# First layer's experts in 64-row two-expert passes, and the depthwise convolution on one engine

### What is the reference?

```python
DEPTH, D_MODEL, CONV_CH, CONV_W = 2, 1024, 512, 31
N_EXPERTS, N_GROUPS, TOP_K, D_EXPERT = 16, 4, 2, 512

def conformer_conv(u, l, P):                      # one of three branches of the mixer
    a, gt = jnp.split(u, 2, axis=-1)
    y = a * jax.nn.sigmoid(gt)
    y = depthwise_conv(y, P['conv_w'][l], P['conv_b'][l])      # 31 taps, 512 channels
    y = jax.nn.silu(layer_norm(y, P['conv_ln_g'][l], P['conv_ln_b'][l]))
    return y @ P['conv_w_o'][l]

def moe(h, l, P):
    t = h.reshape(-1, d)
    s = jax.nn.sigmoid((t @ P['router_w']).astype(jnp.float32))
    ...                                           # best group of 4 experts, top 2 in it, weights w
    out = jnp.zeros_like(t)
    for e in range(N_EXPERTS):
        he = jax.nn.silu(t @ wg[e]) * (t @ wu[e])             # 1024 -> 512
        out = out + combine[:, e:e + 1] * (he @ wd[e])        # 512 -> 1024
    return out.reshape(b, n, d)

for l in range(DEPTH):
    last = l == DEPTH - 1
    # six adaLN rows from w_mod for latent and for context tokens
    x = x + g1 * mix(...)                         # MLA attention, convolution, GQA attention, gated merge
    if not last: xc = xc + cg1 * mix(...)
    x = x + g2 * moe(h2, l, P)
    if not last: xc = xc + cg2 * moe(hc2, l, P)
return x
```

### What does the change do?

The first layer's experts go pair by pair, in passes. A pass has up to 64 rows of each expert of a pair, and the two multiply in the two halves of the array's columns, as in the second layer. A pair needs as many passes as its fuller expert has blocks of 64 rows, at least one; its six slabs are loaded once and kept for all of them. All six slabs now belong to one pair, so the next pair's gate, up and down slabs are loaded as the last pass has read each. Gathered rows and outputs have one buffer, and ScalarE's queue stores the outputs. The first four slabs of the second layer are queued behind the last pair's. The convolution's chunk 3 moves to VectorE, with no terms and no GpSimd additions. GpSimd clears its part of `y_d`, now 16 blocks of 128 rows and not 8, after the modulation rows instead of before them.

```diff
-MSLOT = (4, 5, 1, 2, 3, 0)
-CAP = (P, P // 2)
+CAP = P // 2
+MAXPASS = NT * P // CAP
+NPAIRS = NE // 2
+SLABS = (((4, 5), (2, 3), (0, 1)), ((4, 5), (3, 0), (1, 2)))
...
@@ sync: weights of the first layer's experts
-                with sp.Fori(1, pairs) as q:
-                    for u in range(2):
-                        e = sp.value_load(ni[0:1, bass.ds(2 * q + u, 1)], min_val=0, max_val=NE - 1)
-                        for kind, slot, w in load_item(u, bass.ds(e, 1)):
-
-                            if kind < 2:
-                                sp.wait_ge(m["gu"], 4 * q + (2 * u - 4 + kind + 1))
-                            else:
-                                sp.wait_ge(m["y"], 4 * q + (2 * u - 4 + 2))
-                            load_expert(sp, l, slot, kind, w)
-                        store_item(sp, l, m, u, 2 * q + (u - 2))
...
+                for p in range(1, NPAIRS):
+                    done = sp.value_load(ni[0:1, p:p + 1], min_val=1, max_val=2 * ITEMS)
+                    for kind, (sig, v) in enumerate(((m["gu"], done), (m["gu"], done + 1), (m["y"], done + 1))):
+                        sp.wait_ge(sig, v)
+                        for u in range(2):
+                            load_expert(sp, l, SLABS[l][kind][u], kind, weights[kind][2 * p + u:2 * p + u + 1])
+                done = sp.value_load(ni[0:1, NPAIRS:NPAIRS + 1], min_val=1, max_val=2 * ITEMS)
+                for n in range(4):
+                    if n % 2 == 0:
+                        sp.wait_ge(m["gu" if n == 0 else "y"], done + 1)
+                    load_slab(l + 1, n)
...
@@ tensor: the first layer's experts
-                with pe.Fori(0, rounds) as q:
-                    gate_up(1, q, 1, 16 * q + 16)
-                    outputs(0, q, 0, 16 * q + 16)
-                    gather_T(16 * q + 32, 0)
-                    hidden_T(1, q, 1)
-                    gate_up(0, q, 2, 16 * q + 32)
-                    outputs(1, q, 1, 16 * q + 16)
-                    gather_T(16 * q + 32, 1)
-                    hidden_T(0, q, 2)
...
+                def strips(out, lhs, slots, cols, n):
+                    for k in range(n):
+                        for v in range(2):
+                            mm = pe.matmul(out[v * CAP:(v + 1) * CAP, :], lhs[:, k, v * CAP:(v + 1) * CAP], cols(slab[slots[v]], k),
+                                           start=k == 0, stop=k == n - 1)
+                    return mm
...
+                with pe.Fori(0, count) as u:
+                    loaded = pe.value_load(passes[0:1, bass.ds(u, 1)], min_val=16, max_val=16 * NPAIRS)
+                    pe.wait_ge(m["xtA"], u + 1)
+                    pe.wait_ge(m["xtD"], u + 1)
+                    for kind, B in enumerate((G, UP)):
+                        for v in range(2):
+                            pe.wait_ge(m_in[l][SLABS[l][kind][v]], loaded)
+                        strips(B, xgT[:, 0], SLABS[l][kind], lambda sl, k: sl[:, k, :], KC).then_inc(m["gu"], 1)
+                    gather_T(u + 1, 0)
+                    pe.wait_ge(m["h"], u + 1)
                     for k in range(4):
-                        mm = pe.transpose(HT_[:, k * P:(k + 1) * P], hh[:, u, k * P:(k + 1) * P], ident)
+                        mm = pe.transpose(HT_[k // 2][:, k % 2 * P:(k % 2 + 1) * P], hh[:, k * P:(k + 1) * P], ident)
                     mm.then_inc(m["ht"], 1)
...
+                    gather_T(u + 1, 1)
+                    pe.wait_ge(m["htA"], u + 1)
+                    pe.wait_ge(m["htD"], u + 1)
+                    for v in range(2):
+                        pe.wait_ge(m_in[l][SLABS[l][2][v]], loaded)
+                    for hf, free in enumerate(("yA", "yD")):
+                        pe.wait_ge(m[free], u + 1)
+                        strips(Y[hf], hhT, SLABS[l][2], lambda sl, k: sl[:].rearrange("p (k j) n -> p k (j n)", k=4)[:, k, hf * HALF:(hf + 1) * HALF],
+                               4).then_inc(m["y"], 1)
...
@@ scalar and gpsimd: chunk 3 of the convolution
-                def conv_terms(taps):
...
-                        act.activation(term(w)[:, 0:T // LT, :], ypad[:, 3, 0:T // LT, w:w + SEQ], ACT.Copy,
-                                       scale=convc[:, 3, w:w + 1]).then_inc(s["term"], 1)
...
-                for w in range(1, CW):
-                    pool.wait_ge(s["term"], w)
-                    pool.wait_ge(pool_step, l * (CW - 1) + w)
-                    ins = pool.tensor_tensor(acc, acc, term(w)[:, 0:n, :], ALU.add)
-                    ins.then_inc(pool_step if w < CW - 1 else s["cvd"], 1)
...
@@ vector: the convolution
                 for w in range(CW):
-                    for c in range(3):
+                    for c in range(4):
                         src = ypad[:, c, 0:ns, w:w + SEQ]
...
@@ gpsimd: clearing y_d
-                    pool.memset(normg[:], 0.0).then_inc(s_zset, 1)
-                    pool.wait_ge(s_zset, 2)
-                    rows = y_d[NE * P:ITEMS * P, :].rearrange("(i p) d -> p i d", p=P)
-                    pool.dma_start(rows, normg[:].unsqueeze(1).to_broadcast([P, ITEMS - NE, D])).then_inc(s_zero, 16)
                     for i in range(HEADP, HEADP + 2):
                         bias(i)
                     for i in range(HEADP, DEPTH * NPAIR):
...
                         if i + 2 < DEPTH * NPAIR:
                             bias(i + 2)
+                    pool.memset(normg[:], 0.0).then_inc(s_zset, 1)
+                    pool.wait_ge(s_zset, 2)
+                    rows = y_d[NPAIRS * P:ITEMS * P, :].rearrange("(i p) d -> p i d", p=P)
+                    pool.dma_start(rows, normg[:].unsqueeze(1).to_broadcast([P, ITEMS - NPAIRS, D])).then_inc(s_zero, 16)
```

More of the change, by code:

```diff
@@ L148, in backbone @@
         zT = sb("zT", o, [4, NT * P])
[L149 removed]
+        o += 2048
         o_tm = sb("o_tm", o, [NT, H * VD])
@@ L160, in backbone @@
         tmp3 = sb("tmp3", o, [1536])
+        passes = sb("passes", o, [ITEMS], I32)
         biasq = sb("biasq", o, [2, QUAD])
@@ L223, in backbone @@
         yg2 = sb("yg2", 16384 + 4096 + 8 * PADW, [2, D])
-        chosen = [(xg[:, t % 2, :], yg[:, t % 2, :]) if t < 2 else (xg2[:, t % 2, :], yg2[:, t % 2, :]) for t in range(NT)]
+        chosen = [(xg[:], yg[:]), (xg1[:], yg1[:]), (xg2[:, 0, :], yg2[:, 0, :]), (xg2[:, 1, :], yg2[:, 1, :])]
         ropt = sb("ropt", m0 + 4 * W_CQKV + 1024 + 2048 + 2048 + 256, [4, 256])
@@ L849, in _, with gather_T @@
                 m = M[l]
[L850 to L858, removed]
+                G, UP, HT_ = ps[2], ps[3], (ps[6], ps[1])
+                X, Y = (ps[4], ps[5]), (ps[7], ps[0])
+                def gather_T(u, hf):
+                    pe.wait_ge(m["xg"], 16 * u + 16)
+                    for c in range(4):
+                        mm = pe.transpose(X[hf][:, c * P:(c + 1) * P], xg[:, (4 * hf + c) * P:(4 * hf + c + 1) * P], ident)
+                    mm.then_inc(m["xt"], 1)
                 for key in ((l, "router"), (l, "place"), (l, "h2", T - 1, 0), (l, "h2", T - 1, 1), (l, "h2", T - 2, 0), (l, "h2", T - 2, 1)):
@@ L864, in _ @@
                     bank.wait_read(pe, (l, "w", 1, t))
-                pe.wait_ge(s["ni"], 1)
[L866 to L878, removed]
@@ new lines, in _ @@
+                for hf in range(2):
+                    gather_T(0, hf)
+                pe.wait_ge(s["ni"], 1)
+                count = pe.value_load(ni[0:1, ITEMS:ITEMS + 1], min_val=NPAIRS, max_val=ITEMS)
+                with pe.Fori(0, count) as u:
[8 more added lines that the diff above has]
+                    pe.wait_ge(m["h"], u + 1)
@@ L1024, in _ @@
                     copy_of((l, "b4", t), gkv[:, t, :], pb((l, "b4", t))[:, 0:2 * GKV * GD])
-                conv_terms(range(17, 25))
                 for t in range(T):
@@ L1029, in _ @@
                 act.activation(cstat[:], cstat[:], ACT.Sqrt).then_inc(s["csq"], 1)
-                conv_terms(range(25, CW))
                 act.wait_ge(s["st"], 1)
@@ L1175, in _ @@
                 X0, HT_, Y0 = ps[4], ps[6], ps[7]
-                for name in ("sig", "htA", "yA"):
-                    act.sem_inc(m[name], 1)
-                for u in range(2):
-                    act.sem_inc(m_yo[l][u], 16)
-                act.wait_ge(s["ni"], 1)
-                rounds = act.value_load(ni[0:1, ITEMS + 4:ITEMS + 5], min_val=NE // 2 - 1, max_val=ITEMS // 2 - 1)
-                def tokens(u, q, c):
-                    act.wait_ge(m["xt"], 4 * q + (2 * c + 1))
-                    act.activation(xgT[:, u, 0:4, :], X0[:].rearrange("p (c n) -> p c n", c=4), ACT.Copy).then_inc(m["xtA"], 1)
@@ L1202, in _ @@
-                tokens(0, 0, 0)
-                gate(0, 0, 0)
-                tokens(1, 0, 1)
-                hidden(0, 0, 0)
-                with act.Fori(0, rounds) as q:
-                    gate(1, q, 1)
-                    output(0, q, 0)
-                    tokens(0, q, 2)
-                    hidden(1, q, 1)
-                    gate(0, q, 2)
-                    output(1, q, 1)
```

(141 more changed lines are left out.)

201 lines of the change are left out of this document (50 added, 151 removed).

### What did one profiled run look like?

The page is one execution under the profiler, slowest core; times in us unless marked ns, Lnnn a source line. Parts: engine busy times, 40 slices in busy tenths (PEclk is TensorE's granted clock), DMA queues, the critical chain, the costliest instruction groups (busy, mean ns, idle before and its releaser), DMA issues.

```text
span 1861.3 us, 17323 instructions
## 1 busy us (share of the span) xinstructions
PE 1650.6 (89%) x6317; PEld 862.2 (46%) x6317; DVE 620.3 (33%) x1486; ACT 365.9 (20%) x777; POOL 206.9 (11%) x256
## 2 busy tenths in 40 slices
PE   2599879799999999299999997798899998699897
PEld 0246434466744445244444443364467544434342
DVE  0219967355511114300000001686624212411111
ACT  1114122234500012001111111233324202000000
POOL 3008101231000001200000001154000000000000
PEclk9799989899999999599999999799758998799999
DMA  9222203998003074168998895632300048299996
GB/s 341 102 91 74 90 18 111 326 355 324 22 20 135 0 264 148 36 205 325 327 326 326 326 325 196 227 119 96 130 0 1 29 159 327 92 393 395 393 396 248
DMA packets 155682, 363.92 MB, mean 196 GB/s; under 512 B 7216, under 2 KB 11696, under 8 KB 155616
## 3 DMA queue, kind: packets, MB, share of 16 engines
q1 hardware_dynamic: 141936, 327.08, 48.2%
q0 software_dynamic: 11952, 30.70, 4.7%
q10 hardware_dynamic: 1728, 5.26, 0.7%
HBM read 347.17 MB, written 15.84 MB: 195 GB/s over the span
## 4 chain that ended last, share of the span: by engine, by line
PE 77%; DVE 12%; DMA 4%; issue 3%; POOL 2%; ACT 1%; SPq 0%; POOLq 0%; ACTq 0%; DVEq 0%
PE bank L586 37%; PE bank L877 12%; PE bank L788 9%; PE bank L894 6%; PE bank L580 5%; DVE cv L1418 5%; PE bank L567 2%; PE bank L781 2%; DMA slab<-in_w_mod 2%; POOL cv L1856 2%; PE bank L798 1%; DVE tmp L1463 1%; PE bank L739 1%; PE bank L857 1%; DMA biasq<-in_b_mod 1%
## 5 line engine op out<-in xcount | busy, mean ns | idle before, releaser
L586 PE MATMUL bank<-slab,hT 128*128 128x512 f32 (+2 forms) x1312 | 539.4, 570 | 4.6 <-ACT hT L929 3.1
L586 PEld LDWEIGHTS bank<-slab,hT 128*128 128x128 f32 x1312 | 251.0, 192 | 279.7 <-issue 270.1
L877 PE MATMUL bank<-slab,xgT 128*128 128x512 f32 x512 | 225.1, 598 | 8.6 <-DVE xgT L1752 5.0
L877 PEld LDWEIGHTS bank<-slab,xgT 128*128 128x128 f32 x512 | 96.6, 191 | 127.8 <-issue 123.6
L788 PE MATMUL bank<-slab,xgT 128*64 128x512 f32 x512 | 116.0, 608 | 16.9 <-issue 16.9
L586 PE MATMUL bank<-headT 64*128 64x512 f32 (+3 forms) x192 | 107.2, 646 | 20.2 <-ACT prob L1094 10.9
L1418 DVE SCALAR_TENSOR_TENSOR cv<-ypad,convc,cv 128x512 f32<-128x512 f32 (+1 forms) x180 | 124.1, 763 | 0.0
L894 PE MATMUL bank<-slab,hhT 128*128 128x512 f32 x256 | 112.6, 593 | 0.7 <-ACT hhT L1195 0.7
L1580 DVE TENSOR_TENSOR tmp<-bank,sgt 128x512 f32<-128x512 f32 x24 | 16.6, 692 | 220.8 <-ACT sgt L1117 220.8
L1757 DVE TENSOR_TENSOR hh<-bank,sg 128x512 f32<-128x512 f32 x16 | 11.1, 692 | 230.7 <-PE bank L877 230.7
L788 PEld LDWEIGHTS bank<-slab,xgT 128*64 128x64 f32 x512 | 40.7, 140 | 90.3 <-issue 90.3
(11 more groups left out here) (308 smaller groups left out, 1697.2 us busy)
## 6 DMA issues: line engine op xcount, KB each, us to landing
slab<-in_moe_w_gate SPq DMA_DIRECT2D x32, 2048.0 KB, 15.6
slab<-in_moe_w_up SPq DMA_DIRECT2D x32, 2048.0 KB, 19.4
slab<-in_moe_w_down SPq DMA_DIRECT2D x32, 2048.0 KB, 11.1
slab<-in_w_mod SPq DMA_DIRECT2D x24, 2048.0 KB, 13.2
slab<-in_w_in SPq DMA_DIRECT2D x18, 2048.0 KB, 7.8
slab<-in_w_out SPq DMA_DIRECT2D x4, 2048.0 KB, 9.7
y_d<-yg SPq DMA_DIRECT2D x16, 512.0 KB, 9.1
rowA<-mod_d POOLq DMA_DIRECT2D x8, 512.0 KB, 8.7
```

What stands on the lines that cost most here:

```text
L586: mm = pe.matmul(pb(key)[0:rows, c:c + n], lhs[k], rhs[k], start=k == 0, stop=k == len(lhs) - 1)
L877: mm = pe.matmul(B[:], xgT[:, u, k, :], slab[slot][:, k, :], start=k == 0, stop=k == KC - 1)
```

### How fast was the old version?

| | |
|---|---|
| measured, median of 3 runs | 1863.76 us (1863.56 to 1865.11) |
| the profiled execution's own time | 1863.16 us |
| its span in the trace | 1861.3 us, granted TensorE clock 0.925 on average |
| PE, DVE, ACT, POOL busy | 1650.6, 620.3, 365.9, 206.9 us |
| first layer's experts (788 to 1155 us) | PE busy 357.46 of 367.00 us, clock 0.99, 298 GB/s |
| second layer's experts (1600 to 1861 us) | PE busy 237.16 of 261.00 us, clock 0.97, 342 GB/s |
| items stored in the first layer (y_d<-yg) | 16 |

### Faster or slower?

New time over old: 0.957, so faster.

The changed kernel took 1785.3 us in the median of four executions (1772.45 to 1795.66), against 1864.43 us before (four executions, 1863.56 to 1867.13); the ratio is 0.957, 95% interval 0.9486 to 0.9654. Two executions lay at 1772 and 1775 us and two at 1796, so the median lies between two levels. The profiled execution took 1772.45 us, with a span of 1770.6 us.

The account below looks back on a forecast made before the run. The prediction took TensorE to bound the first layer's experts before the change, and slab loads to set one-pass pairs after it. Experts, convolution, bias rows and earlier slabs summed as 1864 - 21 - 9 - 9 - 2 = 1823 us, range 1795 to 1858.

Parts of the forecast that it names:

- Three one-pass pairs of eight: First layer's experts: with a mean of 64 rows per expert, three of eight pairs need one pass; about 21 us saved.
- A one-pass pair at 32 us and a two-pass pair at 49: First layer's experts: one-pass pairs take about 32 us, set by slab loads, two-pass pairs about 49; 341 us in all.
- 9 us in the first layer from the convolution's fourth chunk moved to VectorE: First layer's convolution: all four chunks on VectorE alone take 81 us against 86, statistics avoid GpSimd's additions; 9 us saved.
- In the second layer it hides behind TensorE: Second layer's convolution: hidden behind TensorE's work, so the forecast sum has no saving for it.
- 9 us from sending the bias rows ahead of the clearing of `y_d`: First layer's attention: bias rows landed in 15.09 us behind the clearing and VectorE waited; clearing afterwards takes back 9 us.
- 2 us from loading the second layer's first slabs earlier, at the layer's border: Border between the layers: loading slabs earlier was to save 2 us.
- The strongest way to the other side: First layer's experts: uneven routing, hardly any one-pass pair, 30 to 50 us lost, about 1880 us; chance of slower 0.07.

### Why the forecast gain was too small

The forecast was 1823 us, 1795 to 1858; measured were 1785.3, a gain of 79 us and not 41. The direction was right, and so was where most of the gain comes from. Two steps failed most: the number of pairs of experts that fit in one pass, and the second layer's attention, which the forecast put at nothing.

The main cause of the gain is that five of eight pairs of experts fit in one pass, with up to 64 rows of each expert. TensorE does two half-array products in the time of one full one (13.88 us for the gate and up products of two experts with 64 rows each, 13.97 for those of one with 128), so 16 items of one expert became 11 passes of two. The experts' products ran 363.9 us before (790.91 to 1154.84) and 321.3 after (766.76 to 1088.09). With every pair forced to two passes they and the layer's border took 98.5 us more, and the kernel 1871.4 us, slower than the 1864 of before.

The profiled execution gained 90.7 us, 50 more than forecast. Of these, 22 are the second layer's attention, 15 the experts with the border behind them (38.4 gained, 23 forecast), 6 the part up to the first expert product (24.2 gained, 18 forecast) and 6 the second layer's convolution. The attention also decides on which side of the range a run lands: executions with its late clock lay at 1796 to 1803 us, just inside, those with the early one at 1772 to 1775.

- **Three one-pass pairs of eight: the term of the sum that was most wrong.** I had no row for the number and took three from the mean of 64 rows per expert, without a working. It was five. Two items took 45.3 us before, a one-pass pair takes 34.4 and a two-pass pair 52.6, so each one-pass pair gains 10.9 and each other one costs 7.3. Five and three give 5 x 10.9 - 3 x 7.3 = 33 us of the 42.6 measured; I put the other 10 down to the two ends, where the first pair's slabs are there already and none follow the last. Three and five would have given 3 x 10.9 - 5 x 7.3 = -4.
- **A one-pass pair at 32 us and a two-pass pair at 49: right in kind, both too cheap.** The 32 us was the second layer's 32.1, which loads the same six slabs but gathers and stores no rows through DRAM. Here the DMA engines ran at 396 GB/s over 34.4 us, 13.6 MB and not 12.6. A two-pass pair takes 52.6 us, the mean of two (52.7 and 52.5), since its successor's loads start only in its last pass. Five times 2.4 and three times 3.6 is 23 us that these prices leave out. At the forecast's prices five and three would have saved 55 us (5 x 32 + 3 x 49 = 307 against 362), so the low prices hid part of the error in the count.
- **9 us in the first layer from the convolution's fourth chunk moved to VectorE: held.** TensorE reached the attention's start 9.6 us earlier (the products at 318.98 and at 309.41 us are the same ones). VectorE's step costs 1.435 us beside GpSimd's additions and 0.655 alone, so a third more steps ended 4.3 us sooner, and the statistics behind them met no GpSimd additions. With the convolution alone given back, the first stretch grew 10.7 us. The page "SBUF — State Buffer" of the Trainium skill says, under "Who interferes with whom", that a VectorE instruction with two SBUF inputs contends with a GpSimd instruction that reads SBUF. The 0.655 against 1.435 us agrees, as the step reads both `ypad` and `cv`.
- **"In the second layer it hides behind TensorE" (the convolution): wrong, by 6 us.** VectorE was done at 1259.5 us there in the kernel before, but GpSimd wasn't: one of its additions is down as 23.5 us, in a stretch full of VectorE's steps, and its last ended at 1279.2. TensorE waited for it, then for ScalarE, and the granted clock was 0.77 from 1275 to 1290 us, against 1.00 around the same products in the kernel after. The addition and the two waits before, then the one wait after:

```profile
1236.66 23.48 POOL cv L1856
1279.22 0.66 PE L580 MATMUL bank<-cst,cv 128*128 128x128 f32 x4 [1.43 <-POOL cv L1856]
1283.65 1.12 PE L580 MATMUL bank<-cst,cv 128*128 128x128 f32 x4 [3.77 <-ACT cT L1045]
```

```profile
1216.48 0.66 PE L550 MATMUL bank<-cst,cv 128*128 128x128 f32 x4 [1.33 <-ACT cT L986]
```

With the fourth chunk alone given back to ScalarE and GpSimd that stretch of the second layer took 124.3 us, 6.4 more than after. I had read only that TensorE was busy until 1276.7 and not who came after it.

- **9 us from sending the bias rows ahead of the clearing of `y_d`: right, and too small.** TensorE's wait at the first attention's start went from 9.4 to 1.4 us, and the units behind it, at a granted clock of 0.50 before (340 to 350 us), ran at 1.00: by the merge (507.31 and 485.10) some 4.6 more were gained, 12.6 in all. Putting 8 MB of clearing ahead again cost 28.2 us. Another 2 us were gained between the merge and the first expert product, which no run takes apart.
- **2 us from loading the second layer's first slabs earlier, at the layer's border: wrong sign.** Between the last expert product and the second layer's first lay 23.0 us before and 27.2 after. Four slabs, 8 MB, are now in flight while the last outputs are stored and gathered back: the last store took 6.70 us to land, and 2.65 before. No run leaves the early slabs out, so that they are the cause is read from the trace and not shown. This table by stretches has the kernel before, then the one after:

```profile
1154.80:1177.80 23.00, 1.99 (x9) 1.58 (x9) 12.95 (x14) 2.55 (x5) 8.68 (x8) 0.60 0.70 245
```

```profile
1088.10:1115.30 27.20, 1.97 (x9) 1.60 (x9) 12.97 (x14) 4.03 (x7) 8.56 (x8) 0.58 0.86 317
```

- **The second layer's attention: not in the forecast at all.** It took 132.4 us in the first profile and 154.1 before, between the same products. TensorE's clock, at 1.2 GHz from about 1263 us on in the profile of after, came back to 2.4 GHz at about 1294, 31 us later; before it stayed low for some 78 us, from about 1330 to 1408. A second profile of the same changed kernel has it low for 89 us and 158.4 us of attention. So this stretch gives 22 us in some executions and takes 4 in others; the executions with the late clock gained 62 to 69 us, and 91 is the lucky case. The convolution alone and the new experts alone didn't bring the early clock: with old experts and the new convolution the stretch was 158.3 us, with new experts and the old convolution 154.2. With both it came in some executions, and with two passes for every pair too (132.5 us in the profile, all five executions within 1.1 us). Filling the 6.2 us in which TensorE idles ahead of it didn't remove the levels. What makes the clock come back early or late stays open.

The strongest way to the other side was eight two-pass pairs at 49 to 52 us and a kernel near 1880. Forced to that, it took 1871.4 us, but this is close by luck: the pairs took 52.2 to 53.7 us and the stretch from the first expert product to the second layer 60 us more than before, where 30 to 50 were forecast, while the rest of the kernel regained 53 us and not 20, 22 of them from the early clock.

### What carries over to other kernels?

Where a gain hangs on data (how many experts fit a pass), price both cases from the trace and give the count's uncertainty to the range: here a pair was worth +10.9 or -7.3 us. A pass that halves the arithmetic may only hand the stage to the loads, so add every byte that moves, the gathered and stored rows too. And before giving GpSimd a share of an elementwise job, measure what VectorE loses beside it.

### What did the runs show of the hardware?

- Beside GpSimd additions of 128x512 a fused multiply-add of VectorE took 1.435 us, alone 0.655; 31 steps lost 24 us beside GpSimd, more than the 20 us of the fourth chunk's own 31 steps. In the second layer one GpSimd addition of 128x256 is down as 23.5 us beside back-to-back VectorE steps, where its neighbours took under 1 us, and the same addition took 23.5 us again with the fourth chunk given back.
- Bias rows of 2 KB each took 15 us to land behind a 4 MB write on the same GpSimd queue. With 8 MB ahead TensorE waited 24.5 us, with nothing ahead 1.4.
- The DMA engines sustained 394 to 396 GB/s on weight slabs of 2 MB.
- In the attention's small products TensorE's clock stayed at 1.2 GHz for 31 us in one execution and for 89 in another of the same program, and in the second TensorE was busy for 5.00 us of every 5 from 1270 to 1340 us. The program has two levels of time, 1772 to 1775 and 1796 to 1803 us. A median of four such executions has no meaning without their list.
